# Releasing weight slots of the down projection one by one, by a counter on the last matmul that reads each

## The edit

A new counter, `slot_read`, is raised by TensorE after the last matmul that reads a slot: in the down stage for the first five of a group's six loads, and in the output projection for the first of a pair's two loads. The load that next takes such a slot waits for that count, in place of the count of the PSUM bank. The last slot of a group and of a pair, and the last pass, keep the wait that they had. Order and rotation of the loads are the same.

```diff
     def read(self, ld, u):
         self.slot_reader[ld.s] = u
+
+    def read_early(self, ld):
+
+        self.nearly += 1
+        ld.early = self.nearly
+        self.slot_reader[ld.s] = self.nearly
...
                 P.op_last = u
-                for ld in ws:
-                    P.read(ld, u)
+                P.read(ws[1], u)
+            P.read_early(ws[0])
         P.sqn[b] = nsq[0]
...
             for kc in range(6):
                 ld = P.load("w_d", 6 * n + kc)
                 P.add("down", b, n, kc, ld, us)
-                P.read(ld, us[3])
+                if kc < 5:
+                    P.read_early(ld)
+                else:
+                    P.read(ld, us[3])
...
             ins = mm(pbk[u.b][:], lhsT=T.mT[:, k, t * 128:(t + 1) * 128], rhs=wv(ws[k // 8], 8, 512)[:, k % 8, :], start=k == 0, stop=k == 15)
+            if t == 3 and k == 7:
+                ins.then_inc(S.slot_read, 1)
         ins.then_inc(S.full[u.b], 1)
...
             if kc == 5:
                 ins.then_inc(S.full[us[t].b], 1)
+            elif t == 3:
+                ins.then_inc(S.slot_read, 1)
...
     def wload(ld):
-        if ld.after is not None:
+        if isinstance(ld.after, int):
+            pool.wait_ge(S.slot_read, ld.after)
+        elif ld.after is not None:
             pool.wait_ge(S.full[ld.after.b], ld.after.full)
```

More of the change, by code:

```diff
@@ L73 @@
 class Load:
-    __slots__ = ("s", "val", "name", "idx", "after", "w9", "w10")
+    __slots__ = ("s", "val", "name", "idx", "after", "early")
 class Plan:
@@ L89, in __init__ @@
         self.slot_reader = [None] * 11
+        self.nearly = 0
         self.wlist = [0, 1, 2, 3]
@@ L120, in load @@
         ld.s, ld.val, ld.name, ld.idx, ld.after = s, 16 * self.nload[s], name, idx, self.slot_reader[s]
+        ld.early = 0
         self.add("wload", ld)
@@ L2141, in build @@
         S.full, S.vdone, S.adone = sems("psum_full", 8), sems("psum_read_dve", 8), sems("psum_read_act", 8)
-        S.w = sems("weight_in", 11)
+        S.w, S.slot_read = sems("weight_in", 11), sem("slot_read")
         S.const, S.prep_act, S.prep_dve = sem("const_in"), sem("prep_act"), sem("prep_dve")
```

## The computation

```python
D_MODEL = 2048
D_FF = 5632

def swiglu(h, w_g, w_u, w_d):
    return (jax.nn.silu(h @ w_g) * (h @ w_u)) @ w_d

def layer(x, mod, ...):
    ...
    x = x + g_a * mix                      # mix = merged @ w_out
    h = rms_norm(x, norm_f) * (1.0 + sc_f) + sh_f
    x = x + g_f * swiglu(h, w_g, w_u, w_d)
    return x, ...

y = rms_norm(x, final_norm)
```

## Where the time went without the edit

| | |
|---|---|
| median of 3 runs | 3882.4 us (3879.02 to 4066.68) |
| profiled execution: its time, its span | 3867.91 us, 3866.9 us |
| TensorE matmul busy | 3390.1 us (88%), 19697 matmuls |
| VectorE, ScalarE, GpSimd busy | 28%, 19%, 6% |
| mean granted TensorE clock, cores | 0.959 to 0.963 |
| chain that ended last | TensorE 76%, DMA 17% |
| idle before up-stage matmuls (L1114) | 73.4 us, of it 59.1 us on loads of w_g |
| idle before down-stage matmuls (L1136) | 86.3 us, all on loads of w_d |
| idle before output projection (L1095) | 19.3 us, on loads of w_out |

### Profiler output for the unedited kernel

How to read it: one execution, slowest core, us unless ns; L and a number is a source line. 1 busy time by engine, 2 the same in 40 slices (tenths; PEclk the granted TensorE clock), 3 DMA queues, 4 the chain that set the end, 5 groups by cost and what they waited for, 6 DMA issues and landing times.

```text
span 3866.9 us, 51919 instructions; the slowest of 8 cores (3826.7 to 3866.9 us)
## 1 busy us (share of the span) xinstructions
PE 3390.1 (88%) x19697; PEld 1720.5 (44%) x19697; DVE 1088.7 (28%) x2685; ACT 720.8 (19%) x1454; POOL 221.5 (6%) x417
## 2 busy tenths in 40 slices
PE   2687888989999989899979989997789987799976
PEld 1344555755566544344434434443334433344432
DVE  1444445226666651131221221001111101201013
ACT  3223555632222210011111111000000000000001
POOL 0000000000000000000000000000000000000000
PEclk9799999999999999899989999998999998999988
DMA  9865544422232279899999979985699955799754
GB/s 207 160 121 103 100 90 92 81 44 57 56 65 65 58 141 196 160 190 194 183 190 185 168 163 194 171 152 88 107 213 172 163 104 110 172 188 170 136 112 111
DMA packets 99922, 525.29 MB, mean 136 GB/s; under 512 B 11808, under 2 KB 35296, under 8 KB 41056
## 3 DMA queue, kind: packets, MB, share of 16 engines
q0 software_dynamic: 61392, 422.60, 63.4%
q1 hardware_dynamic: 38288, 99.37, 7.7%
HBM read 902.53 MB, written 41.98 MB: 244 GB/s over the span
## 4 chain that ended last, share of the span: by engine, by line
PE 76%; DMA 17%; DVE 2%; issue 2%; ACT 1%; another core or an unknown queue 1%; POOL 0%; DVEq 0%; SPq 0%; ACTq 0%; POOLq 0%
PE pbk L1114 19%; PE pbk L979 16%; PE pbk L1136 11%; PE pbk L1073 8%; DMA sb_wsl<-w_g 5%; PE pbk L896 5%; PE pbk L971 4%; PE pbk L1095 4%; DMA sb_wsl<-w_mod 3%; DMA sb_wsl<-w_d 3%; DMA sb_xsl<-x 2%; PE pbk L954 2%; PE pbk L928 2%; DMA sb_wsl<-w_in 2%; DMA sb_wsl<-w_u 1%
## 5 line engine op out<-in xcount | busy, mean ns | idle before, releaser
L1114 PE MATMUL pbk<-sb_hT,sb_wsl 128*128 128x512 bf16 x4224 | 926.4, 382 | 73.4 <-DMA sb_wsl<-w_g 59.1
L979 PE MATMUL pbk<-sb_hT,sb_wsl 128*128 128x512 bf16 x3072 | 684.7, 381 | 10.8 <-DMA sb_wsl<-w_in 4.0
L1114 PEld LDWEIGHTS pbk<-sb_hT,sb_wsl 128*128 128x128 bf16 x4224 | 413.9, 98 | 584.2 <-issue 98.5
L1136 PE MATMUL pbk<-sb_wsl,sb_hid 128*128 128x512 bf16 x1936 | 435.7, 389 | 86.3 <-DMA sb_wsl<-w_d 86.3
L979 PEld LDWEIGHTS pbk<-sb_hT,sb_wsl 128*128 128x128 bf16 x3072 | 299.9, 98 | 358.9 <-issue 19.3
L1136 PEld LDWEIGHTS pbk<-sb_wsl,sb_hid 128*128 128x128 bf16 x1936 | 192.6, 100 | 328.9 <-issue 111.8
L1387 DVE TENSOR_TENSOR sb_hid<-pbk,sb_su 128x512 bf16<-128x512 f32 x132 | 91.3, 692 | 858.3 <-PE pbk L1114 858.3
L896 PE MATMUL pbk<-sb_wsl,sb_hT 128*128 128x512 bf16 x1152 | 296.7, 401 | 25.8 <-ACT sb_hT L1161 10.0
L1161 ACT ACTIVATE sb_pT<-pbk 128x512 bf16<-128x512 f32 x416 | 224.9, 603 | 118.5 <-PE pbk L928 108.4
L1387 DVE TENSOR_TENSOR sb_tB<-pbk,sb_bcg 128x512 f32<-128x512 f32 x96 | 66.1, 689 | 612.2 <-PE pbk L1136 465.8
L1161 ACT ACTIVATE sb_su<-pbk 128x512 bf16<-128x512 f32 x132 | 78.8, 597 | 856.7 <-PE pbk L1114 856.7
(11 more groups left out here) (149 smaller groups left out, 2366.2 us busy)
## 6 DMA issues: line engine op xcount, KB each, us to landing
sb_wsl<-w_in POOLq DMA_DIRECT2D x84, 1024.0 KB, 14.8
sb_wsl<-w_g POOLq DMA_DIRECT2D x66, 1024.0 KB, 22.9
sb_wsl<-w_u POOLq DMA_DIRECT2D x66, 1024.0 KB, 22.0
sb_wsl<-w_d POOLq DMA_DIRECT2D x60, 1024.0 KB, 15.8
sb_wsl<-w_mod POOLq DMA_DIRECT2D x48, 1024.0 KB, 10.3
sb_wsl<-w_ba POOLq DMA_DIRECT2D x24, 1024.0 KB, 17.9
sb_wsl<-w_br POOLq DMA_DIRECT2D x24, 1024.0 KB, 15.9
sb_wsl<-w_out POOLq DMA_DIRECT2D x24, 1024.0 KB, 14.1
```

The lines of the kernel that those rows point to most:

```text
L979: ins = mm(pbk[u.b][:], lhsT=wv(ld, 16, 256)[:, k, c0:c0 + 128], rhs=hT[:, k, b * 512:(b + 1) * 512], start=k == 0, stop=k == 15)
L1114: ins = mm(pbk[u.b][:], lhsT=wv(ld, 16, 256)[:, k, e * 128:(e + 1) * 128], rhs=hT[:, k, b * 512:(b + 1) * 512], start=k == 0, stop=k == 15)
L1136: ins = mm(pbk[us[t].b][:], lhsT=T.hid[:, k, t * 128:(t + 1) * 128], rhs=wv(ld, nk, 512)[:, kk, :], start=k == 0, stop=k == 43)
```

## Forecast, written ahead of the run

TensorE bounds the up stages but alternates with weight loads in the down projection. Waits and clock give at most 178 us; 18 us kept back leaves 3882 - 160 = 3722 us, between 3692 and 3768.

## Timing with the edit

The edit saved 4.8% of the run time.

The changed kernel takes 0.9515 of the time before, 95% interval 0.9494 to 0.9537: some 188 us less (180 to 196 by the interval), or about 3694 us on 3882. The ratios here and in the experiments, and the times given beside them, are of executions in which no die ran at a lower clock than the other; the plain median of the changed kernel's four runs, 3730.6 us, holds two that were disturbed so. The profiled execution took 3696.74 us.

A forecast was written before the change was run, and what follows sets the result against it.

The forecast's parts named there:

- The gaps inside the down stage: Down projection: TensorE's waits before pairs, while six loads start together, would go; at most 86.3 us removed.
- the output projection's part: Output projection: the earlier slot release gives a few us at most, counted as nothing.
- The supply: Down projection: loads beneath matmuls should keep pace with one slot per 6.9 us, as in the up stage at 167 GB/s.
- The way in which it could have become slower: Behind the first up stage: continuous loading makes 6.9 us per slot 8.2 us, costing 200 us; about 3905 us, slower 0.01.
- The up stages behind a down stage, and the last pass: Waits in the up stages after down stages, 41.5 + 12.2 us, and in the last pass, 18.1 us, removed at most.
- The reserve of 18 us: After a block's last pair: 18 us kept back for output stores and vector work colliding with loads and TensorE's banks.
- The clock: After some ten gaps TensorE returns from idleness at a lower clock; about 2 us each, 20 us removed at most.

## Looking back

### Why the prediction was right, and which of its terms were mis-sized

The main cause: before, all six weight slots of a down group became free with the group's last matmul, so that the next group's loads were issued only when TensorE had run dry (the forecast calls a group a pair). With release slot by slot TensorE's waits on weights, from the first down stage to the end, fell from 158.1 us to 4.8 us, and the kernel took 0.9515 of its time (interval 0.9494 to 0.9537), about 3694 us where 3722 us had been forecast, with a range of 3692 to 3768 us. That is close to the range's lower edge, and the interval (3686 to 3703 us) reaches past it: two terms were mis-sized, both the same way.

**The gaps inside the down stage would vanish: right.** Eight waits of 86.3 us together became none; a down stage of 704 matmuls went from 191 us to 152.0 us. With the down stage's part of the change alone the kernel took 0.9505 of its time (0.948 to 0.9531), as much as with the whole change. The prediction had counted the output projection's part as nothing; the wait there stayed at 19.9 us, against 19.3 us.

**The supply would keep pace: right.** It rested on the up stage, which uses a slot at the same 6.9 us and never waited once it was running. The changed down stage runs at full clock for 152 us while 148 GB/s arrive, and a load of w_d issued alone lands in a median of 8.9 us, against 18.9 us in the bunches of before. The way in which it could have become slower, a supply that drops to one slot in 8.2 us, did not come.

**The up stages behind a down stage, and the last pass, would gain their waits too: right.** With the early release left out in the last group of each down stage alone, about 82 us came back (ratio 0.9727), and the waits on w_g and w_u in the up stages and on w_d in the last pass stood at 42.0, 13.1 and 21.6 us, beside 41.5, 12.2 and 18.1 us in the kernel before.

**The reserve of 18 us: this term was too large; 4.8 us of waits remained.** The forecast held it back because the output's stores and the vector work at a block's end would meet the loads and TensorE's banks. They do meet: in the 91 us behind the first down stage 205 to 221 GB/s move, and the loads of w_g and w_u issued there take a median of 30 us to land. But TensorE enters the stretch with five slots filled or under way (three loads of w_g and two of w_u were issued beneath the down stage), an estimated 34 us of matmuls at 6.9 us each, and eats into them; it waited 4.6 us in both up stages together. No wait for a bank of size showed up. What the prediction left out is that the change moves not only the start of the loads but the stock with which the collision is met.

**The clock: this term was too small.** About 20 us were put down, 2 us behind each of some ten gaps. From the first down stage to the last matmul the time fell by 185.8 us where the waits fell by 153.3 us, which leaves 32.4 us; the busy time of the same matmuls fell by as much, from 1098.41 to 1065.95 us. 17.4 us of that are the eight groups behind gaps, 1.8 to 2.4 us each over 38.00 us, as forecast. The rest is 9.4 us in the two up stages and 5.6 us in the last pass, which also began with waits, and with several each: in the last pass's first 32 us the granted clock averaged 0.74. The forecast's ten gaps leave about one for each of these starts. In the kernel before with its gaps filled by matmuls of no use, the groups behind the gaps took some 38.2 us in place of 40.2 us and the kernel 0.9942 of its time, though the loads came as late as ever. So for the groups this is shown to be a cost of idleness; for the up stages and the last pass it is read from the granted clock, and no run changed it alone.

Put right, the forecast's own sum is 158 us of waits, less 5 us that remain, and 32 us of clock, 185 us; the ratio gives 188 us. The 185 us are of one pair of profiled executions, so an agreement this close is partly luck.

The Trainium skill, page "TensorE: Matmul & The Clock Gate", Part 1, gives two levels of the clock, 1.2 GHz when the engine has been idle and 2.4 GHz when it has been busy, and 215.7 ns from one 512-column matmul to the next at the higher one. The trace agrees: 38.00 us for 176 matmuls are 215.9 ns, and the granted clock behind the gaps of some 11 us was 0.50.

### What to carry to other kernels

A buffer's release belongs to the last instruction that reads it, not to the end of the group that it was loaded for: a group that uses every slot of a ring and releases them together has no ring. The sign in a profile is a load queue that waits a few times for very long and then issues a bunch (three waits of up to 47.7 us here, 24 of at most 6.4 us after), while the transfers are idle for about half of the stage (DMA share 0.45 to 0.56 in the three down stages before, 0.82 to 0.87 after). Releasing only one slot early is not half the work done: it shortened the gaps from 11 us to about 4 us, but behind most of them the clock fell all the same and the stages after them started almost without a stock, so that only about half of the gain was there.

### What was not expected of the hardware

The length of a gap did not settle what it cost in clock. With only the first slot of a group released early, eight gaps of 3.2 to 4.4 us were left. Behind five of them the granted clock was 0.50 or 0.51 in the next 3 us, with 8 matmuls in place of 14, just as behind gaps of 11 us in the kernel before. Behind one it was 0.66, and behind two it was 1.00; of two gaps of 3.54 us, one was followed by 1.00 and the other by 0.50. The kernel before has the like among the waits at the start of the second block's up stage. The 3 us behind a wait of 3.04 us and behind one of 2.36 us:

```profile
2858.43:2861.43 3.00, 3.00 (x14) 1.36 (x15) 0.00 (x0) 0.00 (x0) 0.00 (x0) 1.00 1.04 202
2876.86:2879.86 3.00, 3.00 (x8) 1.05 (x9) 0.00 (x0) 0.00 (x0) 0.00 (x0) 0.50 1.05 178
```

So shortening a gap to some 4 us gave back its length, but its clock only now and then; with the gaps gone the clock stayed at 1.00. What decides between the two outcomes of a short gap is left open here.
